# Routing in column halves with an early half gather, and the last down weights loaded elsewhere, in an encoder layer on one core

### What does this kernel compute?

```
u = rmsnorm(h, attn_norm);  p = u @ w_in                       # 2048 -> 6160 columns
y = [conformer_conv(p...), gated_deltanet(p...)]               # 2 x 1024 columns
h = h + y @ w_out                                              # 2048 x 2048
u = rmsnorm(h, ffn_norm)
glog = u @ w_group + b_group        (4)    gsel = argmax(glog), p_group = softmax(glog)[gsel]
elog = u @ w_router + b_router      (4x8)  top 2 of the 8 experts of group gsel
w_k  = softmax(top 2) * p_group
h = h + sum over the 2 experts of w_k * (silu(u @ w_gate[e]) * (u @ w_up[e])) @ w_down[e]
out = rmsnorm(h, final_norm)[:, 16:]                           # 256 tokens
```

### What was edited?

Routing.
- The router's products alternate between the two column halves of the array (chunk parity; 64 output rows each), both halves of the bank are copied, and one product with a constant 0/1 matrix `fold` adds the halves and turns them at once. A dummy product (L810) goes.
- `route` is cut in three: `choose` (the chained steps as far as `oh1`; the group logits are not copied, and one masked add stands in place of a multiply and an add), `exponents`, `weights`.
- `un` is written by ScalarE in four steps for each half, in place of the one pass on VectorE.
- The ranks of the first half are counted inside the projection of the second; for the second half one product is left on the way, and the two for the totals come after the gather.
- `plan` (the number of rounds) comes after the first gathered rows are taken.
- The first gather is split by token half: three of its four column groups of half 0 run before the second half's ranks, the fourth after it, then the groups of half 1. It writes banks 5, 6, 4, 7.
- The work of the second half is put in another order on TensorE and VectorE; GpSimd clears `hid`.

End.
- The down weights of expert 31 go to `half_a[0]`, and wait only for `a_free` of expert 30; the semaphores of down weights are one set for each parity.
- Twelve of the sixteen final-norm products stand before `gate_up(31)`, four after the last `turn_hidden`.
- The last `down` finishes the column blocks that VectorE copies before it begins those that ScalarE copies; the scatter goes by columns 0, 2, 1, 3 in all pairs and waits for ScalarE's copy at its third step.
- VectorE reads the rounds and branches before the last eight adds, which then stand in between the final scalings; the stores are eight blocks of 512 columns, each after its scaling.

```diff
 sp: load_d, load_last_d
-                    sp.dma_start(down_w[i], expert_of(down_v, e, ahead, i)).then_inc(d_full[i], 16)
+                    sp.dma_start(down_w[i], expert_of(down_v, e, ahead, i)).then_inc(d_full[ahead][i], 16)
+            def load_last_d(u):
+                sp.wait_ge(a_free, u + 1)
+                for i in (1, 0):
+                    sp.dma_start(half_a[0][i], down_v[NE - 1, i]).then_inc(d_full[1][i], 16)
...
-                load_d(NE - 2, 1, u)
+                load_last_d(u)
...
-            for i in range(2 * TT):
+            for i in range(4 * TT):
                 sp.wait_ge(fin_dve, i + 1)
-                v = slice(D // 2 * (i % 2), D // 2 * (i % 2 + 1))
-                sp.dma_start(out_v[:, i // 2, v], un[:, i // 2, v]).then_inc(out_stored, 16)
+                sp.dma_start(out_v[:, i // 4, column(i)], un[:, i // 4, column(i)]).then_inc(out_stored, 16)
 pe: second half of the projection, router, ranks, first gather
+            last_chunks(0, SLOTS, KD)
+            last_chunks(1, SLOTS, KD)
+            router_turn(1, 0)
+            pe.wait_ge(route_dve, 1)
+            mm(ranks[:, 0:NE], supper, oh1[:, 0, :], start=True, stop=True)
+            mm(ranks[:, NE:2 * NE], ones, oh1[:, 0, :], start=True, stop=False).then_inc(ranks_done, 1)
+            last_chunks(2, SLOTS, KD)
+            router_product(1, 0)
+            router_turn(1, 1)
+            last_chunks(3, SLOTS, KD - 2)
+            router_product(1, 1)
+            router_turn(1, 2)
+            last_chunks(3, KD - 2, KD)
+            router_product(1, 2)
+            router_turn(1, 3)
+            router_product(1, 3)
+            router_logits(1)
...
+            pe.wait_ge(h_ready, 4 * TT)
+            pe.wait_ge(un_ready, 4)
+            pe.wait_ge(sel_first, 1)
+            first_gather(0, 0)
+            first_gather(0, 1)
+            first_gather(0, 2)
             pe.wait_ge(route_dve, TT)
...
+            mm(ranks[:, NE:2 * NE], supper, oh1[:, 1, :], start=False, stop=True).then_inc(ranks_done, 1)
+            first_gather(0, 3)
+            pe.wait_ge(un_ready, 8)
+            pe.wait_ge(sel_ready, 1)
+            for g in range(4):
+                first_gather(1, g).then_inc(gather_done, 1)
 dve: the order of the second half
+            choose(0); exponents(0); weights(0)
+            add_out(1, 0); add_out(1, 1); take_turned(1, 0)
+            rank(0)
+            select_weights(0, 0)
+            select_gather(0, 0).then_inc(sel_first, 1)
+            add_out(1, 2); take_turned(1, 1); take_turned(1, 2)
+            add_out(1, 3); take_turned(1, 3)
+            choose(1); exponents(1); rank(1)
+            select_gather(1, 0).then_inc(sel_ready, 1)
+            weights(1)
+            select_weights(1, 0).then_inc(selw_first, 1)
 pe: the last pair
+                if last_pair:
+                    pe.wait_ge(gather_read, 4 * p + 4)
+                    pe.wait_ge(hid_ready, 2 * p + 1)
+                    for k4, bank in enumerate((5, 6, 0)):
+                        final_norm_rows(bank, k4)
                 gate_up(p, 1, ...)
...
                 if last_pair:
                     turn_hidden(2 * p + 1)
+                    final_norm_rows(1, 3).then_inc(fin_turned, 1)
+                    last_down(p)
 dve: the end, after the branch past the rounds
+            for i in range(8):
+                dve.wait_ge(scatter_done, first_added + i)
+                add_block(i)
+                if i == 5:
+                    dve.wait_ge(fin_act, 1)
+                    dve.wait_ge(fin_turned, 1)
+                    scaled(0, 0)
+                elif i > 5:
+                    scaled(0, i - 5)
+            scaled(0, 3)
+            dve.wait_ge(fin_act, 2)
+            for q in range(4):
+                scaled(1, q)
```

More of the change, by code:

```diff
@@ L256, in hybrid_kernel @@
         baT = region_s[0:16, 0:T]
-        lgT = rows[0:36, 0:SEQ]
+        lgT = rows[:, 0:SEQ]
+        fold = cst[:, C_FOLD:C_FOLD + 36]
+        logits_tok = [banks[2][:, SEQ + 36 * t:SEQ + 36 * (t + 1)] for t in range(TT)]
+        ranks = banks[3][:, 0:3 * NE]
         ln_sq = [region_u[:, 2 * SEQ * i:2 * SEQ * (i + 1)].rearrange("p (c n) -> p c n", c=2) for i in range(4)]
@@ L860, in _, with last_chunks @@
-            mm(ranks[:, NE:2 * NE], supper, oh1[:, 1, :], start=True, stop=False)
-            mm(ranks[:, NE:2 * NE], ones, oh1[:, 0, :], start=False, stop=True)
+            def last_chunks(q, first, end):
+                for _ in project_out(1, range(first, end), [q]):
+                    pass
+            last_chunks(0, SLOTS, KD)
[3 more added lines that the diff above has]
+            mm(ranks[:, 0:NE], supper, oh1[:, 0, :], start=True, stop=True)
@@ L925, in turn_hidden, with down_part, down @@
                 last.then_inc(hid_turned, 1)
-            def down(u, x_):
+            def down_part(w, x_, n_f, f, q):
+                for v in range(2):
+                    c0 = 2048 * (f % 2) + 1024 * v + BANK * q
+                    last = mm(banks[3 + q][CAP * v:CAP * (v + 1), :], hidT[:, x_, f, :],
+                              w[f // 2][:, c0:c0 + BANK], start=n_f == 0, stop=n_f == KF - 1)
+                return last
+            def down(p, x_):
+                u = 2 * p + x_
                 pe.wait_ge(hidt_ready, u + 1)
@@ L973, in pair @@
                     gate_up(p + 1, 0, None, lambda: turn_hidden(2 * p + 1))
-                down(2 * p + 1, 1)
+                    down(p, 1)
             def one_round(r):
[L977 to L981, removed]
+                if isinstance(r, int):
+                    pe.wait_ge(fin_loaded, 16)
+                else:
+                    gather(r * PAIRS)
                 gate_up(r * PAIRS, 0)
@@ L992, in _ @@
                     one_round(r)
[L994 to L998, removed]
-            last.then_inc(fin_turned, 1)
         @block.scalar
@@ new lines, in _ @@
+            dve.wait_ge(h_loaded, 16)
+            for q in range(4):
+                add_out(0, q)
+            for g in range(4):
+                take_turned(0, g)
+            choose(0)
+            exponents(0)
+            weights(0)
+            add_out(1, 0)
+            add_out(1, 1)
+            take_turned(1, 0)
+            rank(0)
+            select_weights(0, 0)
+            select_gather(0, 0).then_inc(sel_first, 1)
+            add_out(1, 2)
+            take_turned(1, 1)
+            take_turned(1, 2)
@@ L1655, in take_y, with add_block @@
                 last.then_inc(y_dve, 1)
+            def add_block(i):
+                v = h_res[:, i // 4, column(i)]
+                tt(v, v, banks[7 if i % 2 else 2][:, :], ALU.add).then_inc(scatter_read, 1)
             def add_scattered(p):
```

303 lines of the change are left out of this document (177 added, 126 removed).

### What does the profiler show before the change?

The page is one execution under the profiler, slowest core; times in us unless marked ns, Lnnn a source line. Parts: engine busy times, 40 slices in busy tenths (PEclk is TensorE's granted clock), DMA queues, the critical chain, the costliest instruction groups (busy, mean ns, idle before and its releaser), DMA issues.

```text
span 1645.1 us, 18763 instructions
## 1 busy us (share of the span) xinstructions
PE 1579.6 (96%) x7669; PEld 876.0 (53%) x7669; DVE 556.8 (34%) x1123; ACT 236.2 (14%) x464; POOL 51.8 (3%) x54
## 2 busy tenths in 40 slices
PE   8999999999989999889999999999999999999995
PEld 6878778777877444433444344344334434434432
DVE  2666243436778313312213212221221321222122
ACT  2024333321110201001000000000100000000012
POOL 0000020202020000000000000000000000000000
PEclk9999999999999999899999999999999999999997
DMA  9632233213223226579999999999999999999963
GB/s 353 208 143 105 103 103 103 67 36 103 103 103 139 117 102 237 215 314 421 427 428 427 430 429 427 428 428 430 428 428 428 430 429 427 428 429 429 428 290 127
DMA packets 64369, 478.40 MB, mean 291 GB/s; under 512 B 11281, under 2 KB 11826, under 8 KB 37170
## 3 DMA queue, kind: packets, MB, share of 16 engines
q1 hardware_dynamic: 64032, 477.52, 70.7%
q10 hardware_dynamic: 290, 0.23, 0.0%
HBM read 475.63 MB, written 2.10 MB: 290 GB/s over the span
## 4 chain that ended last, share of the span: by engine, by line
PE 77%; DMA 15%; DVE 5%; issue 1%; ACT 1%; SPq 1%; POOL 0%; ACTq 0%; DVEq 0%
PE bank L909 20%; PE bank L648 19%; DMA ring<-in_w_up_dram 14%; PE bank L940 10%; PE bank L954 7%; PE bank L777 6%; PE bank L878 4%; PE bank L708 1%; PE bank L715 1%; PE bank L717 1%; PE bank L924 1%; DVE region_m L1444 1%; DMA region_qy<-in_w_down_dram 0%; PE bank L611 0%; DVE region_m L1475 0%
## 5 line engine op out<-in xcount | busy, mean ns | idle before, releaser
L909 PE MATMUL bank<-ring,region_m 128*64 128x512 f32 x2048 | 457.5, 597 | 8.7 <-DMA ring<-in_w_up_dram 8.2
L648 PE MATMUL bank<-region_u,ring 128*128 128x272 f32 (+1 forms) x1536 | 368.7, 393 | 0.0
L648 PEld LDWEIGHTS bank<-region_u,ring 128*128 128x128 f32 x1536 | 285.1, 191 | 51.8 <-issue 0.9
L909 PEld LDWEIGHTS bank<-ring,region_m 128*64 128x64 f32 x2048 | 141.3, 137 | 287.1 <-issue 266.8
L940 PE MATMUL bank<-region_qy,region_s 128*64 128x512 f32 x1024 | 228.0, 598 | 7.0 <-DMA region_qy<-in_w_down_dram 7.0
L940 PEld LDWEIGHTS bank<-region_qy,region_s 128*64 128x64 f32 x1024 | 74.4, 138 | 154.7 <-issue 154.7
L1647 DVE TENSOR_TENSOR region_s<-region_s,bank 64x512 f32<-64x512 f32 x32 | 22.1, 691 | 344.7 <-ACT region_s L1202 344.7
L878 PEld LDWEIGHTS bank<-region_m,region_u 128*128 128x128 f32 x1024 | 117.0, 194 | 14.6 <-issue 12.2
L954 PE MATMUL bank<-region_m 128*128 128x512 f32 x256 | 123.2, 618 | 1.6 <-DVE region_m L1654 1.6
L878 PE MATMUL bank<-region_m,region_u 128*128 128x128 f32 x1024 | 120.0, 279 | 2.3 <-DVE region_m L1632 2.3
L1662 DVE TENSOR_TENSOR region_h<-region_h,bank 128x512 f32<-128x512 f32 x128 | 88.0, 688 | 79.1 <-PE bank L954 79.1
(11 more groups left out here) (253 smaller groups left out, 955.3 us busy)
## 6 DMA issues: line engine op xcount, KB each, us to landing
ring<-in_w_gate_dram SPq DMA_DIRECT2D x64, 2048.0 KB, 11.7
ring<-in_w_up_dram SPq DMA_DIRECT2D x64, 2048.0 KB, 16.1
region_qy<-in_w_down_dram SPq DMA_DIRECT2D x64, 2048.0 KB, 14.6
ring<-in_w_in_dram SPq DMA_DIRECT2D x48, 1024.0 KB, 6.9
ring<-in_w_out_dram SPq DMA_DIRECT2D x12, 1024.0 KB, 4.9
region_qy<-in_w_out_dram SPq DMA_DIRECT2D x4, 1024.0 KB, 11.8
region_qy<-in_x_dram SPq DMA_DIRECT2D x2, 1024.0 KB, 7.5
region_h<-in_x_dram SPq DMA_DIRECT2D x1, 2048.0 KB, 9.5
```

Source lines behind the costliest of these rows:

```text
L648: last = mm(banks[n % 2][:, 0:width], slot[s][:, 512 * k + P * j:512 * k + P * (j + 1)], uT[:, 4 * g + k, T - width:T], start=g == k == 0, ...
L909: last = mm(banks[x_][CAP * v:CAP * (v + 1), :], uTe[:, 4 * g + k, CAP * x_:CAP * (x_ + 1)], w_gu[v][:, k0:k0 + 512], start=g == k == 0, s ...
```

### How fast was the old version?

| what | value |
|---|---|
| three runs, median | 1646.74 us (1645.59 to 1646.89) |
| profiled execution, its own time | 1647.11 us |
| its span in the profile | 1645.1 us |
| TensorE (PE) busy | 1579.6 us, 96% of the span |
| VectorE (DVE) busy | 556.8 us, 34% |
| ScalarE (ACT) busy | 236.2 us, 14% |
| chain that ended last, by engine | PE 77%, DMA 15%, DVE 5%, the rest under 2% each |

### Did it help?

The edit saved 1.6% of the run time.

The changed kernel takes 1620.55 us (median of four runs, 1616.51 to 1622.77); the kernel before, run beside it, 1646.82 us. The ratio is 0.9837, with a 95% interval of 0.9816 to 0.9859: 1.6% faster, clear of the 0.2% that can be measured. The forecast was 1619.4 us. The profiled execution took 1622.77 us with a span of 1621.0, so 24.3 us less than the profiled execution of before, where the forecast's sum was 27.7.

A forecast was written before the change was run, and what follows sets the result against it. With DMA and TensorE full from 720 to 1587 us, only the two ends count: 9.5 (front) + 8.2 (scatter) + 10.0 (tail) = 27.7, and 1647.1 - 27.7 = 1619.4 us, range 1616.0 to 1626.0.

The forecast's parts named there:

- What bounds the kernel: 720 to 1587 us: DMA and TensorE full and unchanged, so only the stream's beginning and what follows its last load count.
- Front: Routing up to `gate_up(0)`: starts at 667.3 instead of 676.83, 9.5 us earlier, bounds 6.5 to 10.5.
- all before 640 us stays as it is: Ahead of the second half's last quarters: no time changes, TensorE entering those quarters at 637.32.
- rival of traded waits: Second half's routing: TensorE and VectorE wait for each other, 3 us lost, 1622.4 us; chance 0.09.
- The front's gain carries over whole: Expert stream: a microsecond won ahead of 676.83 moves the whole stream, so all 9.5 us count.
- Scatter 8.2 earlier at the end: Last scatter: starts at 1610.7 instead of 1618.91 before counting the front's gain; 6 with low-clock final-norm products.
- the low clock in the final-norm products: Before `gate_up(31)`: 2.5 and 0.8 us more, part of the rival giving 1622.7 us, chance 0.12.
- Tail 10.0 shorter: Last scatter's start to the span's end: 16.2 us instead of 26.2, bounds 7.5 and 10.5.
- The last landing: Kernel's end: the span ends 2.7 us after the last scaling, within 2.3 to 3.1.
- the branch on VectorE: Before the last adds: VectorE's branch past the rounds takes 0.06 us and is hidden; by the fetch rule 1.2 late.
- Sum: Whole kernel: front 9.5, scatter 8.2 and tail 10.0 make 27.7 us, giving 1619.4; forecast's chance 0.72.
- sign of a wrong tail: Kernel's end: stores landing over 3 us after the last scaling would show the forecast wrong.

The follow-up runs named there:

- e6: Changed kernel with half 0 of the first gather no longer done ahead, all group halves coming after the second half's selections; 1626.59 us.
- e5: Changed kernel with expert 31's down weights loaded to the old buffers again, waiting for `down(30)`; 1632.99 us.
- e2: Changed kernel with all router products in one column half of the array; 1620.86 us.
- e7: Changed kernel with seven products of constants filling TensorE's wait in `gate_up(1)`; 1618.40 us.
- e8: Changed kernel with the twelve final-norm products ahead of `gate_up(31)` done three times over, 16 rows each; 1631.61 us.
- e9: Changed kernel with the twelve final-norm products ahead of `gate_up(31)` done three times over, 124 rows each; 1624.80 us.
- e4: Changed kernel without TensorE's reading of the rounds and its branch past them; 1617.99 us, ratio 0.9826.

### Why was the prediction right, point by point?

- **What bounds the kernel** held: DMA and TensorE full in the middle, and both ends count. What e6 adds at the front (6.0) and e5 before the scatter (11.2) is not made up behind it: 894.3 to the last pair in e6, 18.3 for the tail in e5.
- **Front, 9.5 forecast, 11.9 measured** (12.4 counted from the first expert load, which came 0.5 later in this execution). The mis-sized term is the router's products, which I left at 4.0 us for four groups, as before: the two column halves run beside each other, 0.59 instead of 0.99, and e2 prices that at 3.5 us. The first half's router has these products too, so "all before 640 us stays as it is" was wrong as well: TensorE enters the last quarters at 635.61, not 637.32, and 1.7 of the surplus comes from there. Without the column halves the choice would start only 0.5 earlier, counted from the first load (e2: 56.7, before: 57.2), where I had 1.1, so part of the surplus covered a shortfall. From the start of the choice on the working was right: the choice 2.9 (forecast 2.9), from `oh1` to `gate_up(0)` 5.6 (5.6). No rival of traded waits: TensorE idled at most 0.8 us at a time.
- **The front's gain carries over whole**: not quite. At the stream's start 10.7 were left of 11.9, and at the last pair 9.9. The first loss is in `gate_up(1)`: its second half took 9.56, not 8.44, since the clock was low for 10.2 us around that wait and not 6.8; e7 gives it back. The rows of before, chain and window:

```profile
705.82 8.44 PE bank L909 x32
```
```profile
701.80:708.60 6.80, 2.78 (x8) 0.93 (x10) 0.00 (x0) 0.00 (x0) 0.00 (x0) 0.50 0.45 193
```

  The other 0.8 lies in the stream, which differs by as much between executions of the changed kernel; I have no cause for it.
- **Scatter 8.2 earlier at the end, 6.2 measured** (49.4 to 43.2), or 7.8 in executions in which the clock stays. I had named the low clock in the final-norm products as a rival, and dismissed it because the idle time before them was gone. That reason was wrong: e8 and e9 show it without idle time. It came behind the products, and cost 1.5 us in `gate_up(31)` in four of the nine profiles with these products.
- **Tail 10.0 shorter, 8.0 measured.** Scalings were right to 0.2 us. The last landing took 4.8 instead of 2.7, and e4 names the cause: TensorE's branch, with what it fetches. The stores themselves were sized right, 2.7 in e4. I had priced the branch on VectorE, which was hidden as forecast:

```profile
L1853 DVEq COMPARE_BRANCH  x1: 63/63/63, 1600.4 to 1600.4; - x1
```
```profile
L1100 PEldq COMPARE_BRANCH  x1: 4032/4032/4032, 1610.4 to 1610.4; - x1
```

TensorE's branch ends nothing of its own; before, it lay well ahead of the stores, and the shorter tail put the stores onto it. The Trainium skill (Runtime: NRT & Kernel Launch, Instruction fetch mechanics) says that a taken branch past the held code costs a fetch by DMA. TensorE's 4.03 us and the missing q8 line of e4 agree; VectorE's 0.06 would agree only if its target was held, which no run here shows.
- **Sum**: -2.4 at the front (surplus), +2.0 lost in carrying, +2.0 before the scatter, +2.0 in the tail: 27.7 - 3.6 = 24.1, the difference of the two spans (1645.1 - 1621.0). Errors of both signs made the median, 1620.55, nearer to 1619.4 than the terms were. My own sign of a wrong tail, stores landing over 3 us after the last scaling, is what came.

### What carries over to other kernels?

An engine that ends no chain can still cost time through what it makes the DMA engines do; when a tail gets shorter, list what else now falls into it, instruction loads too. When loads and products are both full in the middle, gains at the front pass through only as far as each later wait keeps its length and its clock. And where executions differ in a stage that was not touched, compare stretches of the profile and not totals.

### What did the hardware show that I had not expected?

- TensorE's granted clock fell to 0.50 (1.2 GHz) in unbroken products with 16 contracted rows (72 records in 12.81 us), and not with 124 rows (8.23 us).
- Products in the two column halves of the array, 64 output rows each, ran beside each other: 0.59 against 1.02 us for a group.
- With a 16 KB instruction load beside the stores, one store's issue took 1.35 us instead of 0.33 and its landing 4.3 instead of 2.3; without TensorE's branch, and so without the load, neither was seen.
